# Expert layer of a three-block network: one-hot columns made per expert, a fourth room of one weight tile, residual rows put into the sum banks by product

### What does this kernel compute?

```python
def expert_choice_ffn(h, w_router, w_gate, w_up, w_down):
    b, s, d = h.shape
    cap = EC_CAPACITY * s // N_EXPERTS          # 32 rows of 256
    affinity = jax.nn.softmax((h @ w_router).astype(jnp.float32), axis=-1)
    top_val, top_idx = lax.top_k(affinity.transpose(0, 2, 1), cap)
    xe = jax.vmap(lambda hb, ib: hb[ib])(h, top_idx)
    act = jax.nn.silu(jnp.einsum('becd,edf->becf', xe, w_gate)) * jnp.einsum('becd,edf->becf', xe, w_up)
    ye = jnp.einsum('becf,efd->becd', act, w_down) * top_val[..., None].astype(h.dtype)
    return jax.vmap(lambda yb, ib: jnp.zeros((s, d), yb.dtype).at[ib.reshape(-1)].add(yb.reshape(-1, d)))(ye, top_idx)

# end of third_block
    x = x + merged @ w_out[l]
    x = x + expert_choice_ffn(rms_norm_3(x, norm_ffn_g[l]), w_router[l], w_exp_gate[l], w_exp_up[l], w_exp_down[l])
    return rms_norm_3(x, norm_final_g)
```

### What does the change do?

The one-hot columns of an expert, and four copies of them times the affinities, are made by VectorE for one expert at a time instead of for all at once with GpSimd picking out each expert's. The room that this frees, in a buffer made somewhat larger, becomes a fourth annex room for q9 of expert 0. Its load is issued after that of q8 and before the ring's tiles q1 and q4. The gathering for expert 1 is split in four parts, one after each down tile of expert 0. The four clearing products become four products of the identity with the residual rows, all before the routing's transposes; the adds at the end go, and the last steps read PSUM. The picked rows are stored in order of chunk, so that the gather reads contiguous columns. The way-back products go half by half.

```diff
@@ class Chip
-        self.tok = sb("tok", TT * 3840)
+        self.tok = sb("tok", 2 * SLOT)
@@ def norm_vector
-    k.nc.vector.tensor_scalar(k.xs[:, t, :], k.x[:, t, :], st.rstd[:, t:t + 1], None, ALU.mult).then_inc(m.normed, 1)
+    dst, src = places(t) if places else (k.xs[:, t, :], k.x[:, t, :])
+    k.nc.vector.tensor_scalar(dst, src, st.rstd[:, t:t + 1], None, ALU.mult).then_inc(m.normed, 1)
@@ class Annex
-        self.places = {6: ..., 7: chan, 8: k.tok[:, 0:SLOT]}
+        self.places = {6: ..., 7: chan, 8: k.tok[:, 0:SLOT], 9: k.tok[:, SLOT:2 * SLOT]}
@@ def third_merge_and_experts
+    hot_first, hot_next = [xn[:, at:at + TT * CAP].rearrange("p (t n) -> p t n", t=TT) for at in (1280, 1344)]
+    copies = xn[:, 1408:1408 + TT * P].rearrange("p (t n) -> p t n", t=TT)
+    picked = k.xs[:, :, :].rearrange("p t (c n) -> p t c n", c=DC)
...
@@ sync
             annex.load(sp, 8)
+            annex.load(sp, 9)
             issue(k, sp, ahead[4:])
@@ gpsimd: the whole block goes
-            nc.gpsimd.memset(zeros, 0.0).then_inc(zeroed, 1)
-            pool.wait_ge(weights_ready, 1)
-            hot(1)
-            four_copies(0)
-            with pool.Fori(1, EXP - 1) as e:
...
@@ tensor
-                        last = nc.tensor.matmul(k.ps[:, bank, c * CAP:(c + 1) * CAP], k.xs[:, t, c::DC], hot[:, t, 0:CAP], start=t == 0, stop=t == TT - 1)
+                        last = nc.tensor.matmul(k.ps[:, bank, c * CAP:(c + 1) * CAP], picked[:, t, c, :], hot[:, t, :], start=t == 0, stop=t == TT - 1)
...
-            def clear_sums(banks):
-                for b in banks:
-                    nc.tensor.matmul(k.ps[:, b, :], zeros[:, 0:P], zeros, start=True, stop=True, skip_group_check=True)
+            def residual():
+                for t in range(TT):
+                    for h in range(2):
+                        nc.tensor.matmul(k.ps[:, 2 * t + h, :], k.const("ident"), k.x[:, t, h * BANK:(h + 1) * BANK], start=True, stop=True, skip_group_check=True)
...
             pe.wait_ge(m.stats_ready, m.before["stats_ready"] + TT)
-            clear_sums(range(3))
+            residual()
...
-                if opening:
-                    pe.wait_ge(hot_ready, 1)
-                    gather(hot_next, range(DC)).then_inc(gathered, 1)
-                    clear_sums((3,))
...
                     release(last, q, opening)
+                    if opening:
+                        if j == 0:
+                            pe.wait_ge(hot_ready, 1)
+                        last = gather(hot_next, (2 * j, 2 * j + 1), UP)
+                        if j == NJ - 1:
+                            last.then_inc(gathered, 1)
                 pe.wait_ge(way_ready, e + 1)
-                for t in range(TT):
-                    for h in range(2):
+                for h in range(2):
+                    for t in range(TT):
@@ scalar, tail
-                    act.wait_ge(k.vectors, ADDED + 2 * t + h + 1)
-                    k.achain(nc.scalar.activation(k.ps[:, GATE, :], k.x[:, t, h * BANK:(h + 1) * BANK], ACT.Square, accum_out=...))
+                    ways_added(act, t, h)
+                    k.achain(nc.scalar.activation(k.ps[:, GATE, :], k.ps[:, 2 * t + h, :], ACT.Square, accum_out=...))
@@ vector
+            def by_chunk(t):
+                return picked[:, t, :, :], k.x[:, t, :].rearrange("p (n c) -> p c n", c=DC)
+
+            def hot(e, dst, sem):
+                if not isinstance(e, int) or e > 1:
+                    dve.wait_ge(copies_ready, e)
+                return nc.vector.tensor_tensor(dst, over(k.const("slot_number"), TT), pos[:, :, bass.ds(e, 1)].broadcast_to([P, TT, CAP]), ALU.is_equal).then_inc(sem, 1)
+
+            def four_copies(e, src):
+                for t in range(TT):
+                    last = nc.vector.tensor_tensor(copies[:, t, :].rearrange("p (i n) -> p i n", i=4), over(src[:, t, :], 4),
+                                                   aff[:, t, bass.ds(e, 1)].unsqueeze(2).broadcast_to([P, 4, CAP]), ALU.mult)
+                last.then_inc(copies_ready, 1)
...
-            norm_vector(k, dve, m, st, 1)
+            norm_vector(k, dve, m, st, 1, by_chunk)
...
+            hot(0, hot_first, k.vectors)
+            hot(1, hot_next, hot_ready)
             tokens(0, slice(0, 2))
-            for t in range(TT):
-                last = hot(t, slice(1, EXP))
-            k.vchain(last)
+            dve.wait_ge(hot_ready, 1)
+            four_copies(0, hot_first)
             tokens(1, slice(2, 4), GATHERED - 1)
...
             up(0, True)
-            tokens(GATES)
             way_back(0)
+            four_copies(1, hot_next)
+            tokens(GATES, bank=UP)
+            hot(2, hot_next, hot_ready)
             result(0, True)
-            with dve.Fori(1, EXP - 1) as e:
+            with dve.Fori(1, EXP - 2) as e:
                 up(e)
                 tokens(e + GATES)
                 way_back(e)
+                four_copies(e + 1, hot_next)
+                hot(e + 2, hot_next, hot_ready)
                 result(e)
...
-                    nc.vector.tensor_tensor(k.x[:, t, cols], k.x[:, t, cols], k.ps[:, 2 * t + h, :], ALU.add).then_inc(k.vectors, 1)
...
-                nc.vector.scalar_tensor_tensor(out=k.x[:, t, :], in0=k.x[:, t, :], scalar=st.rstd[:, t:t + 1], in1=gain, ...)
+                nc.vector.scalar_tensor_tensor(out=k.x[:, t, :], in0=k.ps[:, 2 * t:2 * t + 2, :].rearrange("p b n -> p (b n)"), scalar=st.rstd[:, t:t + 1], in1=gain, ...)
```

More of the change, by code:

```diff
@@ L784, in norm_scalar, with norm_vector @@
     root_scalar(k, st, t).then_inc(m.stats_ready, 1)
-def norm_vector(k, dve, m, st, t):
+def norm_vector(k, dve, m, st, t, places=None):
     dve.wait_ge(m.stats_ready, m.before["stats_ready"] + t + 1)
     k.vchain(k.nc.vector.reciprocal(st.rstd[:, t:t + 1], st.root[:, t:t + 1]))
-    k.nc.vector.tensor_scalar(k.xs[:, t, :], k.x[:, t, :], st.rstd[:, t:t + 1], None, ALU.mult).then_inc(m.normed, 1)
+    dst, src = places(t) if places else (k.xs[:, t, :], k.x[:, t, :])
+    k.nc.vector.tensor_scalar(dst, src, st.rstd[:, t:t + 1], None, ALU.mult).then_inc(m.normed, 1)
 def convolve(k, dve, first, chunks, weights, dst):
@@ L3069, in __init__ @@
         chan = k.chan[:, :, :].rearrange("p c s -> p (c s)")[:, 0:SLOT]
-        self.places = {6: k.constants[:, LASTING_CONSTANTS:LASTING_CONSTANTS + SLOT], 7: chan, 8: k.tok[:, 0:SLOT]}
+        self.places = {6: k.constants[:, LASTING_CONSTANTS:LASTING_CONSTANTS + SLOT], 7: chan, 8: k.tok[:, 0:SLOT], 9: k.tok[:, SLOT:2 * SLOT]}
         self.landed = {q: k.sem(f"annex{q}_landed") for q in self.places}
@@ L3094, in third_merge_and_experts @@
     nc = k.nc
[L3095 to L3100, removed]
     router = k.narrow_w[:, 128:256].rearrange("p (c n) -> p c n", n=EXP)
@@ L3126, in third_merge_and_experts @@
     y = xn[:, 0:D]
+    rows = xn[0:EXP, 0:4 * S].rearrange("p (n s) -> p n s", s=S)
+    work, chosen, number, ones = [rows[:, n, :] for n in range(4)]
     xe = xn[:, D:D + DC * CAP].rearrange("p (c n) -> p c n", c=DC)
-    hot_next = xn[:, 1280:1280 + TT * CAP].rearrange("p (t n) -> p t n", t=TT)
-    copies = xn[:, 1344:1344 + TT * P].rearrange("p (t n) -> p t n", t=TT)
-    way = xn[:, 1600:1600 + S]
+    hot_first, hot_next = [xn[:, at:at + TT * CAP].rearrange("p (t n) -> p t n", t=TT) for at in (1280, 1344)]
+    copies = xn[:, 1408:1408 + TT * P].rearrange("p (t n) -> p t n", t=TT)
+    way = xn[:, 1664:1664 + S]
+    picked = k.xs[:, :, :].rearrange("p t (c n) -> p t c n", c=DC)
     GATE, UP, TURNED, Y = 4, 5, 6, 6
@@ L3138, in third_merge_and_experts @@
     y_copied = [k.sem("y_copied0"), k.sem("y_copied1")]
-    zeroed, first_half = k.sem("zeroed"), k.sem("first_half_of_result")
+    first_half = k.sem("first_half_of_result")
     stored = k.sem("stored")
@@ L3144, in third_merge_and_experts @@
     EXPONENTIAL, LOGIT, AFFINITIES, POSITIONS = a0, p0, p0 + TT, p0 + TT + 1
-    GAIN, ADDED, STATS = 16 * (k.count["loads"] + 1), HOT, a0 + TT
-    NORMED = ADDED + 2 * TT
+    GAIN, STATS, NORMED = 16 * (k.count["loads"] + 1), a0 + TT, HOT
     gain = k.chan[:, :, :].rearrange("p c s -> p (c s)")[:, EXP * S:EXP * S + D]
@@ L3151, in ways_added @@
     def ways_added(engine, t, h):
-        engine.wait_ge(way_used, 2 * TT * (EXP - 1) + 2 * t + h + 1)
+        engine.wait_ge(way_used, 2 * TT * (EXP - 1) + TT * h + t + 1)
     gathered, hot_ready = k.sem("tokens_gathered"), k.sem("tokens_hot_ready")
-    weights_ready, copies_ready, way_turned = [k.sem(f"ways_{what}") for what in ("weights_ready", "copies_ready", "turned")]
+    copies_ready, way_turned = k.sem("ways_copies_ready"), k.sem("ways_turned")
     def ring_place(q, opening):
@@ L3191, in _ @@
             sp.wait_ge(stored, 16 * TT)
[L3193 to L3198, removed]
-                for t in range(TT):
-                    last = nc.gpsimd.tensor_copy(copies[:, t, :].rearrange("p (i n) -> p i n", i=4), over(weighted[:, t, bass.ds(e * CAP, CAP)], 4))
```

(46 more changed lines are left out.)

### What does the profiler show before the change?

The page is one execution under the profiler, slowest core; times in us unless marked ns, Lnnn a source line. Parts: engine busy times, 40 slices in busy tenths (PEclk is TensorE's granted clock), DMA queues, the critical chain, the costliest instruction groups (busy, mean ns, idle before and its releaser), DMA issues. The chain is left out here.

```text
span 2117.8 us, 26251 instructions
## 1 busy us (share of the span) xinstructions
PE 1812.8 (86%) x11516; PEld 1131.5 (53%) x11516; DVE 409.1 (19%) x727; ACT 286.2 (14%) x465; POOL 18.6 (1%) x56
## 2 busy tenths in 40 slices
PE   6999999999999999989899997767777677777765
PEld 4857865888588647878787442222222222222221
DVE  1425422333100012456542300000000000000001
ACT  2240303341100002230230100000000000000001
POOL 0000000000000000000000000000000000000000
PEclk9999999999999999999999998888888888888887
DMA  9531370343554323310526799999999999999997
GB/s 321 212 119 41 120 279 12 121 162 144 204 173 158 109 89 130 111 40 9 163 109 283 293 397 430 428 428 429 427 430 427 430 427 430 427 430 429 428 429 317
DMA packets 120008, 558.42 MB, mean 264 GB/s; under 512 B 15544, under 2 KB 50429, under 8 KB 95229
## 3 DMA queue, kind: packets, MB, share of 16 engines
q1 hardware_dynamic: 117193, 547.71, 64.6%
q10 hardware_dynamic: 2740, 9.59, 1.2%
HBM read 556.22 MB, written 1.05 MB: 263 GB/s over the span
## 5 line engine op out<-in xcount | busy, mean ns | idle before, releaser
L3314 PE MATMUL ps<-ring,xn 128*32 128x512 f32 x2016 | 310.4, 747 | 136.0 <-DMA ring<-in_w_exp_up 107.8
L3346 PE MATMUL ps<-ring,hT 128*32 128x512 f32 x1008 | 160.2, 770 | 99.1 <-DMA ring<-in_w_exp_down 91.6
L363 PE MATMUL ps<-hT,ring 128*128 128x256 f32 x1072 | 237.4, 383 | 4.8 <-PEq L1013 2.8
L3314 PEld LDWEIGHTS ps<-ring,xn 128*32 128x32 f32 x2016 | 60.6, 123 | 326.9 <-DMA ring<-in_w_exp_up 174.1
L363 PEld LDWEIGHTS ps<-hT,ring 128*128 128x128 f32 x1072 | 205.2, 192 | 36.2 <-issue 5.1
L836 PE MATMUL ps<-hT,ring 128*128 128x256 f32 x768 | 179.0, 383 | 0.0
L2060 PE MATMUL ps<-hT,ring 128*128 128x256 f32 x704 | 155.1, 384 | 1.8 <-PEq L732 1.8
L3220 PEld LDWEIGHTS ps<-xn,xs 128*128 128x128 f32 x480 | 118.4, 332 | 65.2 <-issue 65.2
L836 PEld LDWEIGHTS ps<-hT,ring 128*128 128x128 f32 x768 | 141.2, 190 | 19.8 <-issue 1.7
L2060 PEld LDWEIGHTS ps<-hT,ring 128*128 128x128 f32 x704 | 135.7, 193 | 21.0 <-issue 2.1
L3346 PEld LDWEIGHTS ps<-ring,hT 128*32 128x32 f32 x1008 | 31.4, 127 | 210.8 <-DMA ring<-in_w_exp_down 148.4
(11 more groups left out here) (546 smaller groups left out, 1432.4 us busy)
## 6 DMA issues: line engine op xcount, KB each, us to landing
ring<-in_w_exp_up SPq DMA_DIRECT2D x63, 2048.0 KB, 27.2
ring<-in_w_exp_gate SPq DMA_DIRECT2D x63, 2048.0 KB, 25.6
ring<-in_w_exp_down SPq DMA_DIRECT2D x63, 2048.0 KB, 26.1
ring<-in_w_in SPq DMA_DIRECT2D x28, 2048.0 KB, 7.7
ring<-in_w_ffn_in SPq DMA_DIRECT2D x11, 2048.0 KB, 8.6
ring<-in_w_in SPq DMA_DIRECT2D x6, 1536.0 KB, 6.5
ring<-in_w_ada SPq DMA_DIRECT2D x4, 2048.0 KB, 18.4
ring<-in_w_out SPq DMA_DIRECT2D x4, 2048.0 KB, 13.5
```

Source lines behind the costliest of these rows:

```text
L363: last = nc.tensor.matmul(k.ps[:, 2 * slot + n // 2, (n % 2) * S:(n % 2 + 1) * S], wt[:, c, n * P:(n + 1) * P], src[:, c, 0:S], start=c == ...
L3314: last = nc.tensor.matmul(k.ps[32 * j:32 * j + 32, bank, :], xe[:, 2 * n + cc, :], slot(q, EFF, opening)[:, cc, j * TILE:(j + 1) * TILE], ...
L3346: last = nc.tensor.matmul(k.ps[32 * i:32 * i + 32, Y + h, :], act_t[:, i, j, :], slot(q, D, opening)[:, i, h * BANK:(h + 1) * BANK], start ...
```

### What were the times without the change?

| what | value |
| --- | --- |
| time, median of 3 runs | 2123.45 us (2122.72 to 2124.05) |
| the profiled execution, its own time | 2119.61 us |
| its span in the profile | 2117.8 us |
| PE busy | 1812.8 us (86%) |
| DVE, ACT, POOL busy | 409.1, 286.2, 18.6 us |
| DMA, whole program | 558.42 MB |
| chain that ended last | DMA 36%, PE 10% of the span |
| of it, down and up tiles | 19% and 17% |
| loads of expert tiles | 63 each of gate, up and down rows in the list of DMA issues, 2048 KB each |
| first refill of a ring slot is issued | 1200.11 us |
| DVE's place scan (L3457) starts, lasts | 1191.66 us, 0.68 us |
| last down tile's products (L3346) start | 2103.60 us |

### Faster or slower?

About level: a run takes 0.37% less time than it did.

| kernel | median, us | range, runs | ratio to the kernel before, 95% interval |
| --- | --- | --- | --- |
| before | 2122.72 | 2120.25 to 2124.05, 7 | 1 |
| changed | 2114.21 | 2111.17 to 2118.07, 7 | 0.9963 [0.9953, 0.9973] |

The change takes 8.5 us off the median; by the ratio 0.37% of 2122.7 us, 7.9 us. The forecast was 2115.4 us.

What follows compares the result with a forecast made beforehand. The prediction took the expert layer as bound by the weight stream, with DMA busy at 429 GB/s. Its terms, 4.9 + 3.9 - 1.5 + 0.7 = 8.0 us, gave 2115.4 us, between 2112.5 and 2119.5 us.

Steps and rivals of the forecast that it cites:

- One tile less, 4.9 us: Before the first ring release: the fourth room loads one more 2 MB tile ahead, shortening the later weight stream by 4.9 us.
- The pause of 3.9 us goes: At 1230 to 1240 us: gathering moved between down tiles releases the next ring slot about 1229.5 us; most of 3.9 us goes.
- perhaps 0.4 us: At the start of expert 0: a faster gather gives perhaps 0.4 us back against 1.8 us of added instructions.
- The identity products delay expert 0 by net 1.5 us: Ahead of the routing's transposes: eight instructions instead of six take about 1.8 us more at 0.9 us each; net 1.5 later.
- The tail, 0.7 us: At the kernel's end: squares no longer wait for adds, though bound mostly by the chain on ScalarE; about 0.7 us goes.
- GpSimd's work on VectorE costs nothing in the loop: In the stream-bound expert layer: one-hot work moved from GpSimd to VectorE costs and brings nothing.

### Why was the prediction right in the sum, and where its steps missed?

The main cause of the outcome: the expert layer ends when a saturated stream of 2 MB weight tiles ends. The change made that stream one tile shorter (4.9 to 5.1 us), and it kept the stream from pausing behind the first six refills of the six-slot ring (3.6 us of missing transfer), because the gathering of the experts' rows became cheaper by reading contiguous columns. All times "from the mark" are counted from the first add of the last merge, which lies ahead of the layer, at 1165.51 us before and 1170.63 after. The last down tile's products came at 938.09 us from the mark before and 929.34 after, 8.75 us earlier; the two causes sum to 8.5 to 8.7. The measured gain is 8.5 us on the medians.

**One tile less, 4.9 us: right in size.** The prediction said that a fourth tile loaded into its own room, ahead of a gap in which all places were full, takes one tile off the stream behind. With the room taken away and nothing else, the last down tile came 5.05 us later; in a second pair, with the gathering in one piece, 4.87 us later, and the medians moved from 2113.16 to 2117.37 us. In the first pair the medians showed only 0.6 us, among runs that scatter over 6 us. Most of the tile did not shorten the gap: with the room the DMA engines ran at 426 instead of 279 GB/s from 10 to 20 us from the mark, during the merge, and stood still only 1.3 us less behind that.

The prediction left out what else the room does. With the fourth tile (q9, the second of expert 0's down tiles) outside the ring, the seventh refill waits for the third down tile (q10) instead of the second. With the gather in one piece and strided, the seventh refill was at 72.20 us with the room and 67.01 without it: 1.75 us of this are a later start, 1.8 us a group of products at a low clock, and 1.6 us are left for the room. The missing transfer was 6.3 and 3.4 us, and the last down tile came at 937.39 and 937.16 us, so the 4.9 us do not show there, though the medians were 2.9 us apart in favour of the room. With contiguous columns the room moved the seventh refill by 1.8 and 3.0 us, still early enough, and gave its full 4.9 to 5.1 us.

**The pause of 3.9 us goes: right in size, wrong in cause.** The prediction put it down to the gathering of expert 1's rows, moved in parts between the down tiles, and had the seventh refill at 1229.5 us, which is 64.0 us from the mark. With that placing and the columns strided as before, it came at 67.95 us, hardly earlier than before the change (68.22); 3.4 us of transfer were missing, and the median was 2119.25 instead of 2114.21 us. One group of 32 products at a low clock (5.46 instead of 3.64 us) holds 1.8 us of that delay, so up to about half of this pause may be the clock's. With the gathering back in one piece, in a kernel with contiguous columns, there was no pause, and the last down tile came at the same time to 0.02 us. What removed the pause is that the gather reads contiguous columns: a group of eight instructions takes 1.08 instead of 2.09 us, the piece of 32 takes 3.76 instead of 7.82 us. The prediction had counted this as "perhaps 0.4 us" once, at the start of expert 0, where it fell on every group ahead of the seventh refill. Two kernels that differ in the columns alone, both with one piece and without the room, took 33.2 and 25.7 us from the first to the seventh refill, 7.5 us apart; three groups and the piece make 3 x 1.0 + 4.1 = 7.1 of it. So the cheap gather is enough by itself. How much the placing does by itself is not shown as firmly: the one kernel that tells it was profiled with the low clock in it, and the placing with strided columns and no fourth room was not run.

The hint was on the page of before: weight loads of the gather took 332 ns each, those of other large groups with 128 columns 190 to 193 ns.

```profile
L3220 PEld LDWEIGHTS ps<-xn,xs 128*128 128x128 f32 x480 | 118.4, 332 | 65.2 <-issue 65.2
...
L836 PEld LDWEIGHTS ps<-hT,ring 128*128 128x128 f32 x768 | 141.2, 190 | 19.8 <-issue 1.7
```

In the changed kernel those of the gather take 208 ns in the mean of all and 191 ns in the stretch around expert 0.

The Trainium skill, "SBUF — State Buffer", section "Door 1: The DMA port swizzle", states that SBUF has lines of 16 bytes, and that accesses which cross to a new line each time pay a penalty, so that four float32 can be strided over freely. The step here was eight float32, 32 bytes, and the trace agrees that it costs: 332 against 191 to 208 ns. By that rule VectorE's read of the normed rows at the same step should slow down as well, and it did, from 0.75 us in the kernel before to 1.15 us in the changed one:

```profile
1168.66 0.75 DVE L791 TENSOR_SCALAR xs<-x,stat 128x1024 f32<-128x1024 f32 x1
```

```profile
1173.77 1.15 DVE L792 TENSOR_SCALAR xs<-x,stat 128x1024 f32<-128x1024 f32 x1
```

**The identity products delay expert 0 by net 1.5 us: missed.** The step was that eight instructions ahead of the routing's transposes (four products of the identity with the residual rows) instead of six (three clearing products) take 1.8 us more, of which a faster gather gives 0.4 us back. The eight took 6.31 us, against 5.38 for six, and the routing's transposes behind them came 0.94 us later, 28.00 against 27.06 us from the mark. The first gather gave 1.0 us back. Net 0.1 us earlier: the first refill at 34.46 against 34.60 us. The 0.9 us each in the prediction took every instruction at the lower clock; the granted clock was 0.50 (1.2 of 2.4 GHz) only for part of them. In the stretches of the changed kernel below it goes from 0.50 back to 1.00 while they run:

```profile
1194.00:1196.00 2.00, 2.00 (x4) 0.87 (x3) 1.83 (x8) 0.00 (x0) 0.00 (x0) 0.50 0.75 320
1196.00:1198.00 2.00, 2.00 (x4) 0.81 (x3) 1.40 (x4) 0.00 (x0) 0.00 (x0) 0.54 0.06 25
1198.00:1200.00 2.00, 1.24 (x8) 0.51 (x6) 0.74 (x4) 0.00 (x0) 0.00 (x0) 1.00 0.00 0
```

**The tail, 0.7 us: near.** The prediction let ScalarE's last squares start without waiting for VectorE's adds. The rearranged squares and the missing adds gave 0.52 us, from 11.09 to 10.57 us behind the start of the way-back products. The profile shows 1.25 us more, but this is the clock and not the change: the last down tile's 16 instructions took 3.19 us before and 1.92 after, and in the experiments anything from 1.92 to 3.64.

**GpSimd's work on VectorE costs nothing in the loop: right, as far as the medians resolve it.** VectorE is 20% busy instead of 19%, and the steady stretch runs at 428 against 429 GB/s. With the room, the contiguous columns and the split placing undone, and all the rest of the change kept, the kernel took 2123.09 us, ratio 0.9999 [0.9987, 1.0011] to the kernel before.

As the profiles measured them, the terms are 4.9 to 5.1 us for the tile, 3.6 for the pause, 0.1 for the start and 0.5 for the tail, 9.1 to 9.3 us together, where the prediction had 8.0; the medians moved by 8.5. That the forecast lies within 0.5 us of the medians is in part luck: it held a cost of 1.5 us that was not there and 0.5 us too much for pause and tail, and the pause went for a reason that the sum did not hold. The 0.6 to 0.8 us between the terms and the medians lie within the scatter of the runs. The cheap gather was the large error: the changed kernel with the split placing and without the new order of the rows had 3.4 us of the pause left, the low clock's part included.

What stays open: with the strided gather, and the split placing and the room kept, the last down tile came 6.47 us later than in the changed kernel, and the transfers missing from 30 to 110 us from the mark explain 5.2 us of it (31.6 against 29.4 MB, at 429 GB/s). The last 1.3 us were not traced, nor why the clock was low for longer in the two kernels with the room and strided columns than in the other six. The scatter of the part ahead of the layer, 8.5 us over eight profiles, was not looked into either.

### What carries over to other kernels?

Where a saturated stream of transfers sets the end, count the bytes left when it starts and the time for which it stands still, and nothing else. Each is a term of its own: a room filled while the engines have slack ahead of the stream is worth one transfer, less what it adds to the wait for the next slot of the ring, and a product that becomes cheaper is worth nothing in the stream but its full cost, times its number, ahead of the release that the stream waits for. When two parts of a change both come before that release, compare each with the moment at which the queued transfers run out; the larger one may make the other needless. And where the part ahead scatters by more than the effect, measure from a mark behind it.

### What did the runs show of the hardware that was not expected?

A weight load of 128 float32 columns took 332 ns in the mean at a step of 32 bytes and 208 to 213 ns from contiguous columns, in four kernels each way. On VectorE an instruction that reads 1,024 elements per partition at the same step took 1.15 us, instead of 0.75 us without it.

The same eight identity instructions took 6.31 to 6.38 us in six profiles and 4.74 us in a seventh, of kernels that differ little ahead of them. In the seventh the granted clock rose from 0.50 within the first 3 us of them, in the changed kernel only near their end. There the first refill came 0.7 us sooner from the mark than in the changed kernel, though its gather was the slower one. So terms of a microsecond around a short stretch of low clock do not come out the same from one execution to the next.
